# Channel rows of a layer's six DRAM bounces permuted, one-instruction GELU, and a reordered first layer, in a four-layer decoder trunk on 8 cores

## What was changed

Channels of the u, a, b (conformer) and pool projections are permuted in the weights, so that scratch row 16 phase + channel holds 16 slots of 272 columns on end. Loads from scratch become one per block (one in all for x), with the samples in the same load, and stores to scratch go by phase (u, v, x) or by four slots (y, d, z). The pool slots are ordered so that each pair shares a window. The convolution's moving operand grows from 336 to 352 columns, that of the windows from 304 to 320. GELU becomes one ScalarE instruction. In layer 0, `cf` of a block follows its u projection, the next block's norm comes before them, 8 prep units run ahead of it all, the scan weights stay in SBUF, x is loaded in halves, and the scan begins after `conv`. Cut to its core:

```diff
-CF_H, CF_W = 4, 340
-PL_H, PL_W = 2, 306
+
+CF_H, CF_W = 4, 4 + M + 5 * NS
+PL_H, PL_W = 2, 2 + M + 3 * NS
...
+SLOT_PL = [8 * (s % 2) + s // 2 for s in range(16)]
+
+
+def pl_pair(p):
+
+    s = 4 * (p // 2) + p % 2
+    return slice(s, s + 3, 2), WINS[SLOT_PL[s] // 4]
...
-    scr = {nm: dscr("scr_" + nm, [L4, 2, 128, T]) for nm in ("u", "v", "y", "x", "d", "z")}
+    scr = {nm: dscr("scr_" + nm, [L4, 128, 16, M]) for nm in ("u", "v", "y", "x", "d", "z")}
...
+            if self.direct:
+                self.wst = Wall[:, 0:4096].rearrange("p (i n) -> p i n", i=8)
+                self.Q = Wall[:, 4096:6144].rearrange("p (r q n) -> p r q n", r=2, q=8)
+            else:
+                self.wst = A.alloc([2, 512], BF16)
+                self.Q = self.G
...
-    def bounce_out(e, nm, l, tile, bi):
-
-        c0, n = BLKS[bi]
-        e.dma_start(out=scr[nm][l].rearrange("t p c -> p t c")[:, :, c0:c0 + n], in_=tile[:, :, c0:c0 + n]).then_inc(*dv("bo_%s%d" % (nm, bi), l))
-
-    def landed(e, nm, l, j):
-
-        for bi, (c0, n) in enumerate(BLKS):
-            if c0 < (j + 1) * M and c0 + n > j * M:
-                e.wait_ge(*on("bo_%s%d" % (nm, bi), l))
+    def phase_out(e, nm, l, tile, bi):
+
+        for j in PHASES_BY[bi]:
+            dst = AP(scr[nm].tensor, l * C * T + j * 16 * 16 * M, [[2 * M, 128], [M, 2], [1, M]])
+            e.dma_start(out=dst, in_=tile[:, :, j * M:(j + 1) * M]).then_inc(*dv("bo_%s%d" % (nm, bi), l, j))
+
+    def landed(e, nm, l, bi):
+        e.wait_ge(*on("bo_%s%d" % (nm, bi), l, PHASES_BY[bi][-1]))
 
     def all_out(nm, l):
-        return [("bo_%s%d" % (nm, bi), l) for bi in range(NB)]
-
-    def phases_of(nm, l, j):
-
-        return AP(scr[nm].tensor, l * C * T + j * M, [[T, 16], [16 * T, 16], [1, M]])
-
-    def bounce_back(e, nm, l, tile):
-        e.dma_start(out=tile, in_=scr[nm][l].rearrange("t p c -> p t c")).then_inc(*dv("bb_" + nm, l))
+        return [("bo_%s%d" % (nm, bi), l, PHASES_BY[bi][-1]) for bi in range(NB)]
+
+    def phase_rows(bi):
+        return slice(16 * PHASES_BY[bi][0], 16 * PHASES_BY[bi][-1] + 16)
+
+    def slots_out(e, nm, l, tile, i):
+
+        e.dma_start(out=scr[nm][l][:, 4 * i:4 * i + 4, :], in_=tile[:, 4 * i:4 * i + 4, :]).then_inc(*dv("bo_" + nm, l, i))
+
+    def channels_back(e, nm, l, tile):
+        for ct in range(2):
+            src = AP(scr[nm].tensor, l * C * T + ct * M, [[2 * M, 128], [16 * 16 * M, 8], [1, M]])
+            e.dma_start(out=tile[:, ct, :].rearrange("p (j m) -> p j m", j=8), in_=src).then_inc(*dv("bb_" + nm, l, ct))
...
-            e.wait_ge(*on("wall", l))
-            e.wait_ge(*on("u_in", l, 7))
+            after(e, *([("wall", l)] if l else prep_done(0)))
+            e.wait_ge(*on("u_in", l, NB - 1))
...
-    def act_gelu1(e, l, q):
+    def act_gelu(e, l, q):
         e.wait_ge(*on("y_ps", l, q))
-        if q:
-            e.wait_ge(*on("z", l, q - 1))
-        e.activation(out=gl, in_=pair_ps(bank["z", l, q], M), func=AF.Square, scale=0.044715 ** 0.5).then_inc(*ev("z0", l, q))
-
-    def act_gelu2(e, l, q):
-        e.wait_ge(*on("z1", l, q))
-        e.activation(out=gl, in_=gl, func=AF.Sigmoid, scale=GELU_C).then_inc(*ev("z2", l, q))
-
-    def dve_gelu1(e, l, q):
-        e.wait_ge(*on("z0", l, q))
-        e.scalar_tensor_tensor(out=gl, in0=gl, scalar=1.0, in1=pair_ps(bank["z", l, q], M), op0=ALU.add, op1=ALU.mult).then_inc(*ev("z1", l, q))
-
-    def dve_gelu2(e, l, q):
-        e.wait_ge(*on("z2", l, q))
-        e.tensor_tensor(out=U[:, 2 * q:2 * q + 2, :], in0=gl, in1=pair_ps(bank["z", l, q], M), op=ALU.mult).then_inc(*ev("z", l, q))
...
+    def u_back(e, l, bi):
+        landed(e, "u", l, bi)
+        e.dma_start(out=U[phase_rows(bi)], in_=scr["u"][l][phase_rows(bi)]).then_inc(*dv("u_in", l, bi))
+
+    def sp_first_in(e):
+
+        for bi in range(NB):
+            e.wait_ge(*on("u_sb", 0, bi, 1))
+            phase_out(e, "u", 0, u_tile(), bi)
+            e.wait_ge(*on("v", 0, bi, 1))
+            phase_out(e, "v", 0, ybr[3], bi)
+            if bi:
+                v_back(e, 0, bi - 1)
+        v_back(e, 0, NB - 1)
+        sp_pl_out(e, 0)
+        after(e, *prep_done(0))
+        e.dma_start(out=h0, in_=h0_d[0]).then_inc(*dv("h0", 0))
+        for bi in range(NB):
+            u_back(e, 0, bi)
 
     def sp_ssm_out(e, l):
-        e.wait_ge(*on("z", l, 7))
-        for j in range(8):
-            e.dma_start(out=phases_of("z", l, j), in_=U[16 * j:16 * j + 16]).then_inc(*dv("bo_z", l, j))
+        for i in range(4):
+            e.wait_ge(*on("z", l, 2 * i + 1))
+            slots_out(e, "z", l, U, i)
...
+        channels_back(e, "z", l, ybr[1])
...
+    def v_back(e, l, bi):
+        landed(e, "v", l, bi)
+        e.dma_start(out=Ecf[phase_rows(bi), :, CF_H:CF_H + M], in_=scr["v"][l][phase_rows(bi)]).then_inc(*dv("v_in", l, bi))
...
-        e.activation(out=Ecf[:, :, CF_H + 256 + 4:CF_W:5], in_=land, func=AF.Copy).then_inc(*ev("land_cf", l))
+        e.activation(out=Ecf[:, :, CF_H + M + 4:CF_W:5], in_=Ecf[:, :, CF_H + 256:CF_H + M], func=AF.Copy).then_inc(*ev("land_cf", l))
...
-        e.wait_ge(*on("y0", l, 15))
-        for j in range(8):
-            e.dma_start(out=phases_of("y", l, j), in_=Ecf[16 * j:16 * j + 16, :, 0:M]).then_inc(*dv("bo_y", l, j))
+        for i in range(4):
+            e.wait_ge(*on("y0", l, 4 * i + 3))
+            slots_out(e, "y", l, Ecf[:, :, 0:M], i)
...
     def sp_pl_in(e, l):
-        after(e, ("bo_y", l, 7), ("land_cf", l), *all_out("x", l))
-        for j in range(8):
-            e.dma_start(out=Epl[16 * j:16 * j + 16, :, PL_H:PL_H + 256], in_=phases_of("x", l, j)[:, :, 0:256]).then_inc(*dv("x_in", l, j))
-            e.dma_start(out=land[16 * j:16 * j + 16], in_=phases_of("x", l, j)[:, :, 256:M]).then_inc(*dv("x_land", l, j))
+        after(e, ("bo_y", l, 3), *all_out("x", l))
+        e.dma_start(out=Epl[:, :, PL_H:PL_H + M], in_=scr["x"][l]).then_inc(*dv("x_in", l))
...
     def sp_pl_back(e, l):
-        e.wait_ge(*on("d", l, 7, 3))
-        for j in range(8):
-            e.dma_start(out=phases_of("d", l, j)[:, :, 0:256], in_=Epl[16 * j:16 * j + 16, :, PL_H:PL_H + 256]).then_inc(*dv("bo_d", l, j))
-            e.dma_start(out=phases_of("d", l, j)[:, :, 256:M], in_=landd[16 * j:16 * j + 16]).then_inc(*dv("bo_ds", l, j))
-        e.wait_ge(*on("bo_d", l, 7))
-        e.wait_ge(*on("bo_ds", l, 7))
-        bounce_back(e, "d", l, ybr[0])
+        for i in range(4):
+            e.wait_ge(*on("d", l, 2 * i + 1, 3))
+            slots_out(e, "d", l, Epl[:, :, PL_H:PL_H + M], i)
+        e.wait_ge(*on("bo_d", l, 3))
+        channels_back(e, "d", l, ybr[0])
...
     def prep_done(l):
+        if l == 0:
+            return [("pr_sa", 0, 3), ("pr_sd", 0, 7), ("pr_v", 0, ("Q", 1, 1))]
...
+    def places(l):
+
+        p = [("cf", bi) for bi in range(NB)] if l else []
+        p += [("pl", i) for i in range(10)]
+        p += [("conv", i) for i in range(8)]
+        p += [("sc", i) for i in range(10)]
+        p += [("scc", i) for i in range(16)]
+        p += [("win", i) for i in range(8)]
+        p += [("gate", (j2, k, i // NB, i % NB)) for j2 in range(2) for k in KORDER for i in range(10)]
+        return p + [("end", i) for i in range(60)]
...
-            return 0 if x < 3 or l == 0 else 5
+            return 0 if x < 3 else 5
         if what == "pl":
             return 0 if l == 0 else 1 + x % 2
         if what == "gate":
-            return 1 if x[1] == KORDER[0] or x[3] != 3 else 0
+            return 1 if l == 0 or x[1] == KORDER[0] or x[3] != 3 else 0
+        if what == "sc" and l == 0:
+            return 2
...
-        s_at[0], s_at[1] = (CONV[0] - 2, CONV[0] - 1) if l == 0 else (2, 3)
+        conv = [i for i, x in enumerate(PLACES[l]) if x[0] == "conv"]
+        s_at[0], s_at[1] = (2, 3) if l else (conv[-1] + 1, conv[-1] + 2)
...
-        return {"cf": 2, "pl": 1}.get(PLACES[i][0], 0) if l == 0 else 0
+        return {"pl": 1, "conv": 1}.get(PLACES[l][i][0], 0) if l == 0 else 0
...
-                act_gelu1(e, l, q_y[i])
+                act_gelu(e, l, q_y[i])
             if i in q_s:
                 act_states(e, l, q_s[i])
-            if i - 3 in q_y:
-                act_gelu2(e, l, q_y[i - 3])
...
-                dve_gelu1(e, l, q_y[i - 2])
             advance(scan, scan_at[i])
-            if i - 4 in q_y:
-                dve_gelu2(e, l, q_y[i - 4])
...
         prep = prep_pe(e, 0, prep_first, eighth)
+        pe_sums(e, 0, 0, six)
+        advance(prep, HEAD_PREP)
         for bi in range(NB):
-            pe_sums(e, 0, bi, six)
+            if bi + 1 < NB:
+                pe_sums(e, 0, bi + 1, six)
             pe_u(e, 0, bi, six)
-            advance(prep, FIRST_PREP)
+            pe_cf_proj(e, 0, bi, six)
+            advance(prep, BLOCK_PREP)
...
+        prep = prep_act(e, 0, prep_first)
+        advance(prep, HEAD_PREP)
         e.wait_ge(*on("par"))
         e.wait_ge(*on("mats"))
-        prep = prep_act(e, 0, prep_first)
```

(148 more changed lines are left out.)

126 lines of the change are left out of this document (69 added, 57 removed).

## The computation

```python
h = rmsnorm(x, norm1_g[i]); proj = h @ w_in[i]                  # 1024 -> 5888
ya = pool_mixer(...)   # trailing means over 2/4/8/16 positions - token, 4 group maps, scale
yb = ssm_mixer(...)    # 16 groups x 64 complex states; z = gelu(y); z * sigmoid(z @ w_glu + b_glu)
yc = bg * conv3(cg * hx)
yd = silu(layernorm(causal_dwconv31(a * sigmoid(b))))
gates = sigmoid(proj[..., OFF_GATE:] + b_gate[i])               # 4 x 1024
merged = sum_k gates[k] * (branch[k] @ w_branch[i][k])
x = x + merged @ w_out[i]
h2 = rmsnorm(x, norm2_g[i]); g, up = split(h2 @ w_ffn_in[i])    # 2 x 2816
x = x + (silu(g) * up) @ w_ffn_out[i]
```

## Baseline

| | |
|---|---|
| time, median of 3 runs | 4532.45 us (4530.57 to 4536.84) |
| profiled execution: time / span of its slowest core | 4529.77 / 4528.2 us |
| TensorE busy | 4134.9 us, 91% |
| VectorE busy | 2218.8 us, 49% |
| ScalarE busy | 1249.2 us, 28% |
| granted TensorE clock, mean of that core | 0.959 |
| DMA | 189,658 packets, 74,272 of them under 512 B, 242.11 MB |
| TensorE busy in 0 to 130 us / 130 to 259 us | 40.78 us at clock 0.73 / 57.98 us at clock 0.71 |
| TensorE busy in 1376 to 1470 us (layer 1, `conv` to `win`) | 69.43 us at clock 0.89 |
| TensorE busy in 1606 to 2320 us (rest of layer 1) | 707.27 us at clock 1.00 |

### Its profile

One profiled execution on the slowest core, in us unless ns is written; L12 is line 12 of the kernel. 1 busy time (PEld: TensorE's weight loads), 2 busy tenths in 40 slices (PEclk: granted clock), 3 DMA queues, 4 the chain that ended last, 5 costly groups with the idle time before them and its releaser, 6 DMA issues.

```text
span 4528.2 us, 67008 instructions; the slowest of 8 cores (4510.8 to 4528.2 us)
## 1 busy us (share of the span) xinstructions
PE 4134.9 (91%) x22448; PEld 2185.6 (48%) x22448; DVE 2218.8 (49%) x4699; ACT 1249.2 (28%) x2233; POOL 148.0 (3%) x281
## 2 busy tenths in 40 slices
PE   2567999999997999999998799999999789999998
PEld 1233455555544455555554445555554445555554
DVE  3346656344365665433346565634435666543234
ACT  2132333210234333301134233321013433330112
POOL 0000000000000000000000000000000000000000
PEclk7778999999999999999999899999999999999999
DMA  3352222621255221512215422261124522161322
GB/s 101 77 98 50 54 45 40 41 39 37 38 91 79 54 47 32 53 23 54 41 43 89 75 52 45 38 44 37 35 46 83 84 53 51 32 46 24 50 36 79
DMA packets 189658, 242.11 MB, mean 53 GB/s; under 512 B 74272, under 2 KB 155296, under 8 KB 187232
## 3 DMA queue, kind: packets, MB, share of 16 engines
q0 software_dynamic: 68816, 149.51, 23.8%
q1 hardware_dynamic: 120512, 88.32, 8.7%
HBM read 342.54 MB, written 45.92 MB: 86 GB/s over the span
## 4 chain that ended last, share of the span: by engine, by line
PE 80%; DVE 8%; issue 4%; ACT 3%; DMA 3%; SPq 2%; DVEq 0%; ACTq 0%
PE ps L364 79%; DVE arena L629 2%; ACT arena L601 1%; DVE arena L740 1%; DVE arena L1156 1%; DVE arena L737 1%; DMA scr_u<-arena 1%; SPq L1036 1%; SPq L975 0%; DMA arena<-xin 0%; DVE arena L1237 0%; PE ps L710 0%; ACT arena L1142 0%; SPq L1037 0%; DMA scr_v<-arena 0%
## 5 line engine op out<-in xcount | busy, mean ns | idle before, releaser
L364 PE MATMUL ps<-arena 128*128 128x436 bf16 (+3 forms) x21808 | 4074.1, 349 | 224.2 <-ACT arena L601 60.1
L364 PEld LDWEIGHTS ps<-arena 128*128 128x128 bf16 x21808 | 2146.7, 99 | 2128.5 <-issue 365.7
L1215 DVE TENSOR_TENSOR arena<-arena,ps 128x436 bf16<-128x436 f32 (+1 forms) x440 | 266.5, 607 | 861.1 <-PE ps L364 853.2
L1206 ACT ACTIVATE arena<-ps 128x436 f32<-128x436 f32 (+1 forms) x440 | 234.3, 534 | 1450.2 <-PE ps L364 1449.9
L1142 ACT ACTIVATE arena<-ps,arena 128x436 f32<-128x436 f32 (+1 forms) x640 | 399.1, 624 | 828.5 <-PE ps L364 813.7
L1156 DVE TENSOR_TENSOR arena<-arena,ps 128x436 f32<-128x436 f32 (+3 forms) x640 | 388.2, 607 | 431.6 <-ACT arena L1142 373.1
L1237 DVE TENSOR_TENSOR arena<-arena,ps 128x436 f32<-128x436 f32 (+1 forms) x480 | 291.0, 607 | 299.8 <-PE ps L364 299.8
L1160 DVE TENSOR_TENSOR arena<-arena 128x436 bf16<-128x436 bf16 (+1 forms) x480 | 294.1, 613 | 86.0 <-DVE arena L1156 86.0
L629 DVE SCALAR_TENSOR_TENSOR arena<-arena 128x436 bf16<-128x436 f32 (+3 forms) x360 | 225.7, 667 | 145.5 <-ACT arena L618 145.5
L601 ACT ACTIVATE arena<-arena 128x436 bf16<-128x436 f32 (+1 forms) x360 | 168.9, 551 | 332.4 <-DVE arena L1185 175.0
L740 DVE SCALAR_TENSOR_TENSOR arena<-arena 128x64 f32<-128x64 f32 (+2 forms) x640 | 163.2, 296 | 34.1 <-DVE arena L737 0.5
(11 more groups left out here) (132 smaller groups left out, 992.9 us busy)
## 6 DMA issues: line engine op xcount, KB each, us to landing
arena<-wffi POOLq DMA_DIRECT2D x88, 512.0 KB, 5.6
arena<-wgate POOLq DMA_DIRECT2D x64, 640.0 KB, 5.9
arena<-wp POOLq DMA_DIRECT2D x28, 512.0 KB, 5.4
arena<-wffo POOLq DMA_DIRECT2D x8, 1792.0 KB, 12.4
arena<-toep POOLq DMA_DIRECT2D x16, 640.0 KB, 7.1
arena<-wout POOLq DMA_DIRECT2D x16, 512.0 KB, 6.4
arena<-wffo POOLq DMA_DIRECT2D x4, 2048.0 KB, 19.4
arena<-xin SPq DMA_DIRECT2D x4, 1744.0 KB, 16.8
```

Source lines behind the costliest of these rows:

```text
L364: last = e.matmul(PS[:, b, 0:n], lhsT=lh, rhs=rh, start=(i == 0), stop=(i == len(pairs) - 1))
L1206: e.activation(out=sgt[:, s, 0:n], in_=PS[:, bank["sgf", l, f, bi], 0:n], func=AF.Silu).then_inc(*ev("sgf", l, f, bi))
L1215: e.tensor_tensor(out=ub[:, f - FGROUPS[g][0], c0:c0 + n], in0=sgt[:, slot["ub", l, f, bi], 0:n], in1=PS[:, bank["ub", l, f, bi], 0:n], op ...
```

## Measured

Change in run time: -4.9%.

The changed kernel takes 4318.25 us against 4536.84 us in the same session, 218.6 us less; the ratio is 0.9507, 95% interval 0.9479 to 0.9534, which is 223 us of the 4532 us recorded before.

A forecast was written before the change was run, and what follows sets the result against it. TensorE, busy 91% of the span, was taken to bound the kernel, with roughly 390 us idle. Front 95, four layers 56 and round trips 4 summed to 155 us saved, giving 4378 us, between 4335 and 4430.

The forecast's parts named there:

- TensorE bounds the kernel, and the time moves only by what shrinks its idle: Whole kernel: TensorE is busy 91% of the span; only shrinking its roughly 390 us of idle moves the time.
- The four waits of the front fall from 151 to 62 us: First 259 us: input wait 31.7 to 24, other norm waits 57.5 to 25, u 43.9 to 10, v 17.9 to 3.
- GELU's VectorE wait goes: Each layer's mixer: the output matmuls' 9.4 us wait for the old GELU's last VectorE step disappears.
- The wait before the first gates halves: Each layer's mixer: the 10.3 us until the pool tensor is stored halves, as three quarters of it leave earlier.
- The scan's wait falls a little: Each layer's mixer: the 12.4 us wait for the scan falls by some 2 us with VectorE relieved.
- Table loads and wider operands cost 3 us a layer: Each layer: GELU's table loads, two of 1.28 us per use, eight uses, mostly hidden; with wider operands 3 us charged.
- The z round trip that ends layer 0's mixer gives another 4: End of layer 0's mixer: the pool and z round trips together give another 4 us.
- The sum of a layer: Each layer's mixer: about 17 us gained less 3 us charged for table loads and wider operands; four layers give 56 us.
- rows and large loads: Experiments' rival, whole kernel: DRAM rows and few large loads bring most of the gain, over 110 us; no chance given.

## Afterwards

### Why the direction was right and the time too high

The largest single cause of the 223 us is the order of layer 0's front. Before the change TensorE idled between serial norms and projections, and then waited 43.9 us for u and 17.9 us for v, whose bounces stood in the transfer queue behind the preparation of the scan's weights. With the old order put back alone (norm and u serial, conformer projection after it, preparation not ahead, bounces behind it) the kernel took 4386 to 4393 us, ratio 0.9692 against 0.9507, about 84 us (71.8 us by the spans of the profiled executions), and layer 0's convolution began 83.2 us later. So of the 134.2 us by which the convolution begins earlier after the change, 83.2 are this order. With the old contents of the transfer queue put back as well, it began 18.2 us later still. The remaining 32.8 us hold the earlier arrival of x, 7.0 us, since TensorE's first matmul is at 24.7 us with this old order and was at 31.7; what else is in them was not parted.

The step of the prediction that failed is its first, that "the time moves only by what shrinks" TensorE's idle time: the same matmuls also became 45.3 us shorter at a higher granted clock, where the sum had 6. Point by point:

- *TensorE bounds the kernel, and the time moves only by what shrinks its idle*: half wrong, and this cost most. The span fell by 215.4 us where the sum had 155; of the 60 missing, 39 are TensorE's busy time and 21 its idle time. Idle time fell by 170.1 us against 149 forecast (155 less 6). Busy time fell by 45.3 us for the same number of matmuls, against 6 us forecast for the front alone. The granted clock of the slowest core rose from 0.959 to 0.983. In layer 2, from the convolution to the windows, 6.7 of 12.8 us gained are busy time at clock 0.98 instead of 0.89. Matmuls of 436 columns take about 0.36 us each behind long waits and 0.18 to 0.19 us in long runs. The Trainium skill (TensorE: Matmul & The Clock Gate, "What's actually happening") names two levels of the clock, 1.2 and 2.4 GHz, and the trace agrees.
- *The four waits of the front fall from 151 to 62 us*: mis-sized. They fell to 46.8. The first was forecast well (24, measured 24.1). 25 us were left for the later norm waits, and 20.7 remained; 10 for u, which waits no more before the convolution; 3 for v, measured 2.0. Small waits beside them, mostly of the preparation, fell from 9.2 to 2.0 us and were not in the sum. TensorE's busy time there fell by 21.0 us, at a clock of 0.92 instead of 0.72 (1.3 of them are state matmuls that now come later). So the front gave 132 us to the convolution's first matmul, not 95.
- *GELU's VectorE wait goes*: right; it was 33.5 us in all and is not in the trace after. With the four-instruction GELU put back alone the kernel took 4352.5 us, 40 us more: 19.8 us of that wait came back, the wait for the short convolution's VectorE step rose from 0.6 to 10.6 us, and TensorE's busy time rose by 10.7.
- *The wait before the first gates halves*: mis-sized; all 10.3 us of a layer went. With layout, parts and late stores put back together the kernel took 4366 to 4368 us (57 us more), with the stores late alone 4341.0 us (29 us more). So in the new kernel earliness is about half, number and shape of the transfers the other half. Both runs also brought waits that the kernel before had hardly had: 21.8 and 8.3 us for the short convolution (4.8 before the change), and with late stores alone 17.2 us behind the load of x (2.1 before). So neither number is a share of the 223 us.
- *The scan's wait falls a little*: wrong. In layers 1 to 3 it is as before (12.4, 11.4 and 12.4 us, after 12.8, 11.4 and 12.4), and in layer 0, where the scan now begins later, it rose from 13.3 to 21.2 us.
- *Table loads and wider operands cost 3 us a layer*: less. The loads cost ScalarE 1.28 us each and 28 of them stand before GELU (106 loads in all against 59), but TensorE waits only 2.0 us in all for the gates' sigmoid. Ten matmuls of the convolution take 1.66 instead of 1.59 us at the full clock, about 0.6 us a layer. The Trainium skill (ScalarE: Activation LUTs, "What ACT_TABLE_LOAD costs") gives 1283 ns for the load, which is the trace's mean too, and about 1380 ns more for a drain. By that the 28 would cost 75 us of ScalarE, an estimate; the trace has loads that follow the instruction before them within 0.02 us instead.
- *The z round trip that ends layer 0's mixer gives another 4*: right for z; TensorE waited 4.0 us for its return before and does not after.
- The sum of a layer was 17 - 3 = 14 us; the three later layers gave 21.8, 27.8 and 25.2. In layer 2, from the convolution to `w_out`, idle time fell by 17.7 us, and 7.8 us more were busy time at the higher clock. That the idle time comes so near the 17 is in part luck: the gates' wait fell by 11.2 us there instead of 5, the scan's not at all, and 1.9 us behind the load of x are new.

That rows and large loads, which the change is named for, bring the most does not hold: with the old layout, parts and late stores put back the kernel still keeps a ratio of 0.9633. They act in the mixers, where a late store holds a buffer; in the new front they moved the convolution by 1.2 us. The single costs (order 84, queue about 18, layout and stores 57, GELU 40) add to 199 us, each uncertain by about 15; the rest was not parted, and the single costs need not add.

### What to carry to other kernels

When TensorE is 90% busy and waits often, price each wait removed with the clock that follows it: here 45 us of 215 came as shorter matmuls. Putting one part of a change back prices it in the new kernel and can bring a wait that the old one never had; compare its waits with both kernels. Look at what a transfer queue's next entry waits for: a wait of its issuer for unrelated work holds all that stands behind it, and one late group of stores can hold a tiny one that another engine needs. Serial chains ahead of the first full stretch (norm, projection, weight preparation) are worth filling with any ready matmuls before touching the steady state.

### What the runs showed of the hardware beyond that

One large load was not quicker to land than eight small ones. Transfers of the kernel with layout, parts and late stores put back, and of the kernel after (count, KB each, median us from issue to landing):

```profile
arena<-scr_x SPq DMA_DIRECT2D x32, 136.0 KB, 9.2
```

```profile
arena<-scr_x SPq DMA_DIRECT2D x4, 1088.0 KB, 23.4
```

Eight loads of a layer, in 544 B pieces, land 9.2 us after the issue of each. The one load of the same bytes lands 23.4 us after its issue; in DRAM it reads 8.7 KB on end per partition, and in SBUF it too writes runs of 544 B. But the eight are issued one behind another: from the first issue to the ScalarE copy that waits for the last, the four layers take 24.1, 22.6, 21.4 and 21.0 us with eight loads, and 23.9, 23.4, 23.7 and 23.9 with one. TensorE waits 4.5 us for it in layer 1, and with the stores late alone 17.2 us in all. The Trainium skill (DMA: Bandwidth & Descriptors, "Specifications") names 512 B as the least transfer for full rate; both forms lie above it, so by that rule they should not differ in rate, and these times do not speak against it.
